# A hybrid decoder trunk: products of the joint tiles moved in the orders of A, D and C, and C's weight sums made on GpSimd in two halves

## The chip, the cores and the metric

The kernel runs on one core of a Trainium2 chip. The metric is the device time of one execution, in microseconds. Five engines work side by side and meet by semaphores: TensorE (PE in the rows; PEld is its weight load), VectorE (DVE), ScalarE (ACT), GpSimd (POOL) and SyncE (SP), which issues every DMA here. All numbers are float32 unless a row says otherwise.

## What is computed

Two layers, each with four groups of eight heads that share one input and one output projection: A (attention with a forget decay), B (latent attention), C (attention on the top 256 keys of an indexer) and D (a window of 128 keys with sinks). Each group's output is multiplied by a SiLU gate.

```python
def hybrid_layer(x, ...):
    h = split_cols(x @ w_in)
    out_a = causal_dense_attention(qa, ka, va, key_valid, HEAD_DIM ** -0.5, decay)
    out_b = mla_attention(h['b_cq'], h['b_ckv'], h['b_kr'], ...)
    out_c = dsa_sparse_attention(...)
    out_d = sliding_window_sink_attention(...)
    mixed = jnp.concatenate([
        out_a * jax.nn.silu(h['a_g']), out_b * jax.nn.silu(h['b_g']),
        out_c * jax.nn.silu(h['c_g']), out_d * jax.nn.silu(h['d_g'])], axis=-1)
    y = mixed @ w_out
    return layer_norm(ALPHA * x + y, ln_g, ln_b)
```

The change touches only how the columns of `x @ w_in` for a gate and for the queries of the next pair are made (`a_g` with the next `a_q`, and the same for D and C), and when.

## The kernel before

**Pairs and steps.** A plan (class `Plan`) writes one list of items, and each engine walks the list and does its part of each. In a layer the heads of A, D, B and C go two at a time: four pairs each, numbered p = 0 to 3. A pair has nine steps, one for each block of 128 queries, from the last block (step 0, 1040 keys) to the first (step 8, 16 keys; layer 1, the last, leaves it out). In a step `pair()` puts, in this order: the near keys of the step (GpSimd, only C), the scores (TensorE, L1634) with VectorE's maxima (L2279), the reciprocal and the normalisation of the step before (VectorE L2291, GpSimd L2425 to L2432), the value product of an earlier pair of blocks (L1678), the transposes of the probabilities of two steps before in two halves (TensorE L1661, copied out by ScalarE L1886), and the exponentials (ScalarE L1873). Work for later pairs is laid between: `put(idx, work)` adds to step `idx`, the first work stands before the second half of the transposes (in D all stand behind it), the rest behind it; `put(idx, nothing)` takes that first place. `by_side(idx, work)` is for work that TensorE has no part in. `TOP_RATE` says how many instructions of C's top-k search VectorE does at each place.

**The joint tiles.** A gate tile G and a query tile Q of the next pair are made together by seven half-size products, P1 to P7, each for two halves of the columns (j = 1, 0) (TensorE, L1589, x4 in the program and x8 in the trace). P1 and P2 read G's weights alone. P6, P7, P5 and P3 read sums of weights S2, S3, S1, S4, which item `ws7` makes by four additions of 128x512, on GpSimd (L2363) in A and D and on VectorE (L2217) in C; they wait for both tiles' loads. P7, P6, P5 and P4 read input sums T3, T2, T1, T4; in C's pair 0 VectorE makes T3 (L2222). P2 adds onto P1's bank and P3 onto P5's, so those pairs share a bank. VectorE takes the products out (L2182 P2, L2189 P6, L2192 P7, L2195 P5, L2198 P3, L2201 P4 and others), ScalarE P1 (L1829) and P2's tanh (L1833). The weights lie in `w_ring`, two tiles deep; a tile is loaded when the tile two before it is done with. In A three products of 348 columns of the next pair's keys (L1572) are laid in steps 0 to 2.

**Banks.** Scores use two pairs of banks in turn. `p_bank` is the fifth bank; `next_bank` is the first bank of the pair that the next step's scores use first; `this_bank` is of the pair that this step's last scores lie in. A product waits until its bank is free, and the next user waits until it is taken out.

Of the kernel before, what the change touches and what calls it, by code (L numbers as in the profile page):

```python
# [7 lines left out]
ALU = mybir.AluOpType  # L8
# [8 lines left out]
NP = NH // 2  # L17
# [46 lines left out]
W_SUMS = ["S3", "S1", "S2", "S4"]  # L64
X_SUMS = [("T1", 0, 4), ("T3", 0, 4), ("T2", 0, 4), ("T4", 0, 2), ("T4", 2, 4)]
# [6 lines left out]
TOP_RATE = {"A": [[2, 2], [2, 1], [2, 2], [1, 1], [1, 1, 1], [1, 1, 1], [1, 1, 1], [1, 1, 1], [1, 1]],  # L72
            "D": [[1, 1], [1], [1, 1], [1, 0, 1], [1, 1], [1, 2], [3, 1, 1], [3, 1, 1], [3, 1, 1]],
# [175 lines left out]
class Plan:  # L249
# [131 lines left out]
    def unit(self, l, br, p):  # L381

        to, at = (br, p + 1) if p + 1 < NP else ("D", 0)
        wg = self.open("G", br, p)
        wq = self.open("AQ" if to == "A" else "Q", to, at)
        u = self.take("unit")
# [16 lines left out]
        def sums():  # L403
            self.add("ws7", on="dve" if br == "C" else "pool", **base)
# [333 lines left out]
    def joined(self, l, br, p, put, by_side):  # L738
# [6 lines left out]
        def one(idx, m, j, bank):  # L745
            put(idx, lambda: product(m, j, bank()))
# [8 lines left out]
        if br == "A":  # L755
            one_of_keys = lambda idx, work: put(idx, lambda: work(bank=next_bank))
            for idx, work in enumerate(keys):
                one_of_keys(idx, work)
            one(0, "P1", 1, p_bank)
            one(1, "P2", 1, p_bank)  # L760
            one(2, "P1", 0, p_bank)
            by_side(3, sums)
            put(3, nothing)
# [13 lines left out]
        elif br == "D":  # L777
# [10 lines left out]
            one(3, "P4", 1, this_bank(0))  # L788
            one(4, "P3", 1, p_bank)
            one(4, "P5", 0, this_bank(1))  # L790
            one(4, "P4", 0, this_bank(0))
            put(5, lambda: product("P3", 0, self.free_bank(1)))
# [4 lines left out]
        else:  # L797
            if p == 0:
                by_side(2, lambda: self.x_sums(l, True, "T3", 0, 4, on="dve"))
            by_side(1, sums)  # L800
            for idx in (0, 1, 7):
                put(idx, nothing)
            for idx, m, j, bank in ((0, "P1", 1, p_bank), (1, "P2", 1, p_bank), (2, "P6", 1, next_bank),
                                    (2, "P1", 0, p_bank), (3, "P7", 1, next_bank), (3, "P2", 0, p_bank),
                                    (4, "P6", 0, next_bank), (4, "P5", 1, p_bank), (5, "P7", 0, next_bank),
                                    (5, "P3", 1, p_bank), (6, "P4", 1, next_bank), (6, "P5", 0, p_bank),
# [93 lines left out]
def build(nc, t_in, out):  # L900
# [10 lines left out]
    with ctx:  # L911
# [978 lines left out]
        def _(dve):  # L1890
# [75 lines left out]
            for it in items:  # L1966
# [241 lines left out]
                elif kind == "ws7" and it["on"] == "dve":  # L2208
                    for wt in (it["wg"], it["wq"]):
                        dve.wait_ge(w_ld[wt % 2], 16 * (wt // 2 + 1))  # L2210
                    dve.wait_ge(S["max_done"], end_of[(l, "B", NP - 1)])
                    dve.wait_ge(S["pj_full"], it["upto"]["pj"])
                    n = len(W_SUMS) * it["u"]
                    for name, one, other, op in (("S3", "A11", "A21", ALU.subtract), ("S1", "A21", "A22", ALU.add),
                                                 ("S2", "S1", "A11", ALU.subtract), ("S4", "A12", "S2", ALU.subtract)):
                        n += 1
                        dve.tensor_tensor(part_of_w(it, name), part_of_w(it, one), part_of_w(it, other), op  # L2217
                                          ).then_inc(S["w_sum"], 1)
                        dve.wait_ge(S["w_sum"], n)
# [85 lines left out]
        def _(pool):  # L2305
# [13 lines left out]
            for it in items:  # L2319
# [32 lines left out]
                elif kind == "ws7" and it["on"] == "pool":  # L2352
# [3 lines left out]
                    pool.wait_ge(S["pv_done"], 2 * it["upto"]["pv"])  # L2356
                    if it["br"] == "A":
                        pool.wait_ge(S["fall_st"], 16 * NB * (l + 1))
                    n = len(W_SUMS) * it["u"]
                    for name, one, other, op in (("S3", "A11", "A21", ALU.subtract), ("S1", "A21", "A22", ALU.add),  # L2360
                                                 ("S2", "S1", "A11", ALU.subtract), ("S4", "A12", "S2", ALU.subtract)):
                        n += 1
                        nc.gpsimd.tensor_tensor(part_of_w(it, name), part_of_w(it, one), part_of_w(it, other), op  # L2363
                                                ).then_inc(S["w_sum"], 1)
                        pool.wait_ge(S["w_sum"], n)
# [163 lines left out]
```

## Time and profile before

| | us |
|---|---|
| median of 3 runs | 2827.75 (2826.92 to 2831.2) |
| the profiled execution, its own time | 2827.66 |
| its span in the profile | 2825.8 |
| TensorE busy | 2741.4 (97%) |
| VectorE busy | 1772.1 (63%) |
| ScalarE busy | 1061.0 (38%) |
| GpSimd busy | 804.0 (28%) |
| granted clock of TensorE, mean | 0.996 |

Times in the profile are from the start of the span. A group's idle time is that of its engine just before it, with the one that ended it. Matmuls are pipelined and their ends are modelled, so a busy TensorE still hides small gaps. The first layer takes about the first 1440 us.

### The profile page before, as it was taken

To read this page: it belongs to the slowest core of one execution; us is meant where nothing else is said; L and a number is where in the kernel's file an instruction comes from. 1 tells how busy PE (TensorE), PEld (TensorE's weight loads), DVE (VectorE), ACT (ScalarE), POOL (GpSimd) and SP (SyncE) were. 2 spreads that over 40 slices of the span, in tenths; PEclk is the share of its full clock that TensorE was granted. 3 is DMA by queue.
4 is the path that set the end of the run, shared out by engine and by line. 5 is a ranking of instruction groups with operands and counts; after the bars stand their busy time and mean duration, and the time that the engine had idled before them with its cause. 6 is when DMAs were issued, how large, how long until landed. Compare 5 with 4: busy or idle time off the path is not lost. (4 is left out here: it accounts for less than half of the span.)

```text
span 2825.8 us, 41425 instructions
## 1 busy us (share of the span) xinstructions
PE 2741.4 (97%) x13882; PEld 1708.2 (60%) x13882; DVE 1772.1 (63%) x4495; ACT 1061.0 (38%) x3094; POOL 804.0 (28%) x1443
## 2 busy tenths in 40 slices
PE   8999999999999999999999999999999999999998
PEld 6446777666566666744464467776665666676443
DVE  4546777777798545365535367777687874543664
ACT  4333444344455445510032334443435553445000
POOL 1202444222132445510002034332322224545000
PEclk9999999999999999999999999999999999999999
DMA  5101111111101011142220011112111101211521
GB/s 205 53 24 47 46 46 35 66 40 61 40 18 35 22 55 67 57 159 81 99 85 15 27 43 46 48 34 72 33 63 40 33 18 35 81 33 51 174 83 45
DMA packets 92872, 163.42 MB, mean 58 GB/s; under 512 B 11696, under 2 KB 67648, under 8 KB 90872
## 3 DMA queue, kind: packets, MB, share of 16 engines
q1 hardware_dynamic: 92664, 160.77, 17.6%
q8 instruction: 116, 1.90, 0.3%
q14 instruction: 92, 0.75, 0.1%
HBM read 126.53 MB, written 32.08 MB: 56 GB/s over the span
## 5 line engine op out<-in xcount | busy, mean ns | idle before, releaser
L1572 PE MATMUL ps_s<-xT,w_ring 128*128 128x348 f32 (+4 forms) x1696 | 540.1, 470 | 14.5 <-DVE small L2279 9.6
L1886 ACT ACTIVATE arena<-ps_t 16x32 f32<-16x32 f32 (+3 forms) x1048 | 368.6, 374 | 469.5 <-PE ps_t L1661 412.4
L1572 PEld LDWEIGHTS ps_s<-xT,w_ring 128*128 128x128 f32 x1696 | 312.9, 190 | 214.9 <-issue 90.0
L1873 ACT ACTIVATE arena<-arena,small 128x1040 f32<-128x1040 f32 (+8 forms) x544 | 371.8, 683 | 153.3 <-DVE small L2279 153.1
L1913 DVE MAX8 small<-score 128x8 f32<-128x1040 f32 (+5 forms) x360 | 333.4, 926 | 6.4
L2429 POOL TENSOR_SCALAR strips<-arena,small 128x16 f32<-128x16 f32 x384 | 113.5, 296 | 770.4 <-DVE small L2291 770.4
L1915 DVE MATCH_REPLACE8 score<-small,score 128x1040 f32<-128x1040 f32 (+5 forms) x360 | 328.8, 913 | 0.0
L1661 PE MATMUL ps_t<-ident,arena 128*128 128x128 f32 (+1 forms) x2016 | 305.2, 278 | 9.1 <-ACT arena L1886 8.1
L1634 PE MATMUL ps_s<-feat 64*128 64x272 f32 (+12 forms) x1680 | 296.3, 453 | 6.0 <-DVE gate L2198 3.1
L2432 POOL TENSOR_SCALAR arena<-arena,small 128x1024 f32<-128x1024 f32 (+7 forms) x384 | 293.0, 763 | 0.0
L1661 PEld LDWEIGHTS ps_t<-ident,arena 128*128 128x128 f32 (+1 forms) x2016 | 226.2, 140 | 109.8 <-issue 63.3
L1678 PE MATMUL ps_o<-arena 128*64 128x256 f32 (+5 forms) x2752 | 262.1, 335 | 11.3 <-ACT arena L1886 10.3
L1541 PE MATMUL ps_s<-arena,xT 128*128 128x512 f32 (+1 forms) x768 | 263.1, 497 | 2.3 <-ACT squares L1781 1.6
L1678 PEld LDWEIGHTS ps_o<-arena 128*64 128x64 f32 (+1 forms) x2752 | 181.6, 136 | 127.5 <-issue 60.8
L1634 PEld LDWEIGHTS ps_s<-feat 64*128 64x128 f32 (+1 forms) x1680 | 137.7, 182 | 112.5 <-issue 82.1
L1541 PEld LDWEIGHTS ps_s<-arena,xT 128*128 128x128 f32 x768 | 128.8, 193 | 120.6 <-issue 120.6
L2151 DVE SCALAR_TENSOR_TENSOR score<-arena,small,score 128x1040 f32<-128x1040 f32 (+6 forms) x98 | 116.5, 1198 | 128.0 <-ACT arena L1858 121.7
L2425 POOL TENSOR_SCALAR arena<-arena,small 128x256 f32<-128x256 f32 (+2 forms) x160 | 66.5, 426 | 321.7 <-DVE small L2291 320.5
L1589 PE MATMUL ps_s<-xT,w_ring 128*128 128x260 f32 (+1 forms) x640 | 153.0, 385 | 1.8 <-ACT feat L1829 1.4
L1589 PEld LDWEIGHTS ps_s<-xT,w_ring 128*128 128x128 f32 x640 | 117.0, 191 | 20.0 <-issue 4.2
L2329 POOL TENSOR_SCALAR small<-small 128x1 f32<-128x1 f32 (+1 forms) x26 | 6.1, 233 | 412.6 <-issue 340.5
L2301 DVE SCALAR_TENSOR_TENSOR mixg<-ps_o,gate 128x256 f32<-128x256 f32 (+1 forms) x144 | 56.3, 391 | 105.3 <-PE ps_o L1678 104.9
(295 smaller groups left out, 3760.5 us busy)
## 6 DMA issues: line engine op xcount, KB each, us to landing
w_ring<-in_w_feat SPq DMA_DIRECT2D x78, 512.0 KB, 3.6
mixed<-mixg SPq DMA_DIRECT2D x128, 128.0 KB, 1.7
score<-resid SPq DMA_DIRECT2D x16, 512.0 KB, 5.4
feat<-mixed SPq DMA_DIRECT2D x16, 512.0 KB, 6.3
arena<-in_w_out SPq DMA_DIRECT2D x4, 1536.0 KB, 8.0
resid<-score SPq DMA_DIRECT2D x9, 512.0 KB, 3.0
cT<-falls SPq DMA_DIRECT2D x8, 520.0 KB, 5.2
feat<-falls SPq DMA_DIRECT2D x8, 520.0 KB, 5.7
```

The costliest lines, as they stand in the source:

```text
L1541: mm = pe.matmul(ps_s[0:M, bank, 0:n], xT[:, k, cols], wv[:, k, :], start=(k == 0), stop=(k == KT - 1))
L1572: mm = pe.matmul(ps_s[:, bank, 0:w], w_ring[:, wt % 2, k, :], xT[:, k, c0:c0 + w], start=(k == 0), stop=(k == KT - 1))
L1589: mm = pe.matmul(ps_s[:, bank, 0:w], w_of[:, k, :], part_of_x(l, PART_OF_X[m], k, k + 1)[:, 0, w * j:w * j + w], start=(k == 0 and m not i ...
L1634: mm = pe.matmul(score_bank(ch, e)[0:M, 0:ch["w"]], q[r:r + HD, qc], k[r:r + HD, k0 + ch["c0"]:k0 + ch["c0"] + ch["w"]], start=True, stop= ...
L1661: mm = pe.transpose(ps_t[0:w, tg % 2, c * BLK:c * BLK + M], p_row(it, h, k0, w), ident[0:M, 0:M])
L1678: mm = pe.matmul(ps_o[HD * e:HD * e + HD, at:at + w], v_of(br, p, e, kb, rows), arena[0:rows, src:src + w], start=(j == 0), stop=(j == len ...
L1873: nc.scalar.activation(p, p, ACT.Exp, scale=-1.0, bias=nm[:, e:e + 1], accum_out=psums[0:M, st % 4, e:e + 1]).then_inc(S["exp_done"], 1)
L1886: a = nc.scalar.activation(dst, src, ACT.Copy)
L1913: dve.max(top8, seen).then_inc(S["top_step"], 1)
L1915: dve.match_replace(seen, top8, seen, TAKEN).then_inc(S["top_step"], 1)
L2151: dve.scalar_tensor_tensor(sc, src, w, sc, ALU.mult, ALU.add).then_inc(S["acc_done"], 1)
L2432: nc.gpsimd.tensor_scalar(p, p, inv, 1.0, ALU.mult, ALU.mult).then_inc(S["nrm_done"], 1)
```

## The change

In A the keys' first product goes behind P1 in step 0, into another bank, and P2 of step 3 goes before the second half of the transposes. In D P5 and P3 of half 0 move up and P4 moves back, with other banks. In C P3 of step 7 goes before the second half of the transposes, P5 and P4 of step 6 change places, and the sums of weights are made on GpSimd: S3 and S1 in step 0, S2 and S4 in step 1. The sums, the products and the loads are otherwise the same ones.

```diff
-TOP_RATE = {"A": [[2, 2], [2, 1], [2, 2], [1, 1], [1, 1, 1], ...
-            "D": [[1, 1], [1], [1, 1], [1, 0, 1], [1, 1], [1, 2], ...
+TOP_RATE = {"A": [[1, 1, 2], [2, 1], [2, 2], [1, 1], [1, 1, 1], ...
+            "D": [[1, 1], [1], [1, 1], [1, 0, 1], [1, 0, 1], [1, 2], ...
-        def sums():
-            self.add("ws7", on="dve" if br == "C" else "pool", **base)
+        def sums(names=W_SUMS):
+            self.add("ws7", names=names, **base)
         if br == "A":
-            one_of_keys = lambda idx, work: put(idx, lambda: work(bank=next_bank))
-            for idx, work in enumerate(keys):
-                one_of_keys(idx, work)
             one(0, "P1", 1, p_bank)
+            put(0, lambda: keys[0](bank=this_bank(0)))
+            put(1, lambda: keys[1](bank=next_bank))
+            put(2, lambda: keys[2](bank=next_bank))
             one(1, "P2", 1, p_bank)
             one(2, "P1", 0, p_bank)
             by_side(3, sums)
-            put(3, nothing)
             one(3, "P2", 0, p_bank)
...
             one(3, "P7", 0, next_bank)
             one(3, "P5", 1, p_bank)
-            one(3, "P4", 1, this_bank(0))
+            one(3, "P5", 0, this_bank(0))
+            one(4, "P3", 0, next_bank)
             one(4, "P3", 1, p_bank)
-            one(4, "P5", 0, this_bank(1))
-            one(4, "P4", 0, this_bank(0))
-            put(5, lambda: product("P3", 0, self.free_bank(1)))
+            one(4, "P4", 1, this_bank(0))
+            one(5, "P4", 0, p_bank)
...
-            by_side(1, sums)
-            for idx in (0, 1, 7):
+            put(0, lambda: sums(W_SUMS[:2]))
+            put(1, lambda: sums(W_SUMS[2:]))
+            for idx in (0, 1):
                 put(idx, nothing)
...
-                                    (5, "P3", 1, p_bank), (6, "P4", 1, next_bank), (6, "P5", 0, p_bank),
+                                    (5, "P3", 1, p_bank), (6, "P5", 0, p_bank), (6, "P4", 1, this_bank(0)),
                                     (7, "P3", 0, p_bank)):
...
-                elif kind == "ws7" and it["on"] == "pool":
+                elif kind == "ws7":
                     for wt in (it["wg"], it["wq"]):
                         pool.wait_ge(w_ld[wt % 2], 16 * (wt // 2 + 1))
                     pool.wait_ge(S["pj_full"], it["upto"]["pj"])
-                    pool.wait_ge(S["pv_done"], 2 * it["upto"]["pv"])
+                    if it["br"] == "C":
+                        pool.wait_ge(S["max_done"], end_of[(l, "B", NP - 1)])
+                    else:
+                        pool.wait_ge(S["pv_done"], 2 * it["upto"]["pv"])
...
+                    for name in it["names"]:
+                        one, other, op = W_SUM_OF[name]
                         nc.gpsimd.tensor_tensor(part_of_w(it, name), part_of_w(it, one), part_of_w(it, other), op
                                                 ).then_inc(S["w_sum"], 1)
-                        pool.wait_ge(S["w_sum"], n)
+                        pool.wait_ge(S["w_sum"], len(W_SUMS) * it["u"] + W_SUMS.index(name) + 1)
```

VectorE's own part for `ws7`, four additions with a wait after each, is taken out.

GpSimd, from the start of step 0 in C's last joint pair of layer 1, before the change (near,score is the near keys' sum, arena,small the normalisation):

```order
L2411 TENSOR_TENSOR feat<-near,score 128x256 x3
L2411 TENSOR_TENSOR arena<-near,score 128x256
L2429 TENSOR_SCALAR strips<-arena,small 128x16
L2432 TENSOR_SCALAR arena<-arena,small 128x1024
L2429 TENSOR_SCALAR strips<-arena,small 128x16
L2432 TENSOR_SCALAR arena<-arena,small 128x1024
L2411 TENSOR_TENSOR feat<-near,score 128x256 x2
```

The same place after the change (every line number below the removed code is lower):

```order
L2402 TENSOR_TENSOR feat<-near,score 128x256 x2
L2354 TENSOR_TENSOR feat<-w_ring 128x512
L2354 TENSOR_TENSOR w_ring<-w_ring 128x512
L2402 TENSOR_TENSOR feat<-near,score 128x256
L2402 TENSOR_TENSOR arena<-near,score 128x256
L2420 TENSOR_SCALAR strips<-arena,small 128x16
L2423 TENSOR_SCALAR arena<-arena,small 128x1024
L2420 TENSOR_SCALAR strips<-arena,small 128x16
L2423 TENSOR_SCALAR arena<-arena,small 128x1024
L2354 TENSOR_TENSOR feat<-w_ring 128x512
L2354 TENSOR_TENSOR feat<-w_ring,feat 128x512
L2402 TENSOR_TENSOR feat<-near,score 128x256 x2
```

S3 and S1 now stand ahead of step 1's near keys, and S2 and S4 ahead of step 2's.

TensorE, step 0 of A's pair 1 in layer 0, from the scores of 512 columns to the scores of step 1, before:

```order
L1634 MATMUL ps_s<-feat 128x512 x4
L1572 MATMUL ps_s<-xT,w_ring 128x348 x8
L1661 MATMUL ps_t<-ident,arena 128x128 x2
L1657 MATMUL ps_t<-ident,strips 48x128
L1589 MATMUL ps_s<-xT,w_ring 128x260 x4
L1634 MATMUL ps_s<-feat 128x456 x4
```

and after:

```order
L1636 MATMUL ps_s<-feat 128x512 x4
L1591 MATMUL ps_s<-xT,w_ring 128x260 x4
L1663 MATMUL ps_t<-ident,arena 128x128 x2
L1659 MATMUL ps_t<-ident,strips 48x128
L1574 MATMUL ps_s<-xT,w_ring 128x348 x8
L1636 MATMUL ps_s<-feat 128x456 x4
```

P1 (the 260 columns) and the keys' product (348 columns) changed places around the transposes.

TensorE, step 7 of C's last joint pair in layer 1, before (xT,feat is P3, ps_o the value product):

```order
L1634 MATMUL ps_s<-feat 128x144 x2
L1661 MATMUL ps_t<-ident,arena 128x128 x3
L1657 MATMUL ps_t<-ident,strips 48x128
L1661 MATMUL ps_t<-ident,arena 128x128 x3
L1657 MATMUL ps_t<-ident,strips 48x128
L1589 MATMUL ps_s<-xT,feat 128x256 x4
L1678 MATMUL ps_o<-arena 64x256 x6
```

and after:

```order
L1636 MATMUL ps_s<-feat 128x144 x2
L1663 MATMUL ps_t<-ident,arena 128x128 x3
L1659 MATMUL ps_t<-ident,strips 48x128
L1591 MATMUL ps_s<-xT,feat 128x256 x4
L1663 MATMUL ps_t<-ident,arena 128x128 x3
L1659 MATMUL ps_t<-ident,strips 48x128
L1680 MATMUL ps_o<-arena 64x256 x6
```

P3 moved in between the two halves of the transposes, and the value product stands right behind the second.

## Rows read from the trace of the kernel before

**Rows 1.** The page's first part: busy us (share of the span) and instructions.

```profile
PE 2741.4 (97%) x13882; PEld 1708.2 (60%) x13882; DVE 1772.1 (63%) x4495; ACT 1061.0 (38%) x3094; POOL 804.0 (28%) x1443
```

**Rows 2.** Waits of TensorE: waiting line, releaser, us in total, times, longest us.

```profile
PE ps_s L1589 <- DVE small L2279: 12.6, 6, 2.2
PE ps_s L1572 <- DVE small L2279: 9.6, 10, 1.6
PE ps_t L1661 <- ACT arena L1886: 8.1, 14, 0.8
PE ps_s L1634 <- DVE gate L2198: 3.1, 6, 0.5
```

**Rows 3.** Timeline, C pair 2, layer 1: start us, us, instruction [idle before <-releaser].

```profile
2514.68 0.33 SPq L1277 DMA_DIRECT2D w_ring<-in_w_feat  x1
...
2523.38 0.28 POOL L2429 TENSOR_SCALAR strips<-arena,small 128x16 f32<-128x16 f32 x1 [7.85 <-DVE small L2291]
2523.52 0.69 DVE L2217 TENSOR_TENSOR feat<-w_ring 128x512 f32<-128x512 f32 x1
...
2523.64 1.55 POOL L2432 TENSOR_SCALAR arena<-arena,small 128x1024 f32<-128x1024 f32 x1
...
2526.01 1.09 PE L1661 MATMUL ps_t<-ident,arena 128*128 128x128 f32 x8
...
2528.02 0.42 DVE L2182 SCALAR_TENSOR_TENSOR gate<-gate,ps_s 128x256 f32<-128x256 f32 x1
...
2529.31 1.97 PE L1589 MATMUL ps_s<-vw,feat 128*128 128x256 f32 x8 [2.20 <-DVE small L2279]
```

**Rows 4.** Timeline, C pair 1, layer 0: steps 0 to 2.

```profile
1059.63 1.40 POOL L2411 TENSOR_TENSOR feat<-near,score 128x256 f32<-128x256 f32 x2
...
1061.83 0.48 DVE L2279 CUSTOM_DVE_ANT_0 arena<-ps_s,feat,small 128x256 f32<-128x256 f32 x1
...
1068.82 1.99 PE L1589 MATMUL ps_s<-vw,feat 128*128 128x260 f32 x8 [1.98 <-DVE small L2279]
```

**Rows 5.** Timeline, C pair 0, layer 0: T3 on VectorE in step 2.

```profile
1012.51 2.32 DVE L2222 TENSOR_TENSOR vw<-xT 128x2080 f32<-128x2080 f32 x1
1012.62 2.35 POOL L2429 TENSOR_SCALAR strips<-arena,small 128x16 f32<-128x16 f32 x1 [1.71 <-DVE small L2291]
...
1014.74 0.42 DVE L2189 TENSOR_TENSOR gate<-ps_s,feat 128x260 f32<-128x260 f32 x1
...
1015.52 1.37 PE L1634 MATMUL ps_s<-feat 64*128 64x400 f32 x8
```

**Rows 6.** Groups of GpSimd by form: count, busy us, mean ns.

```profile
L2432 POOL TENSOR_SCALAR arena<-arena,small 128x1024 f32<-128x1024 f32 x48 | 59.1, 1232 | 0.0
...
L2363 POOL TENSOR_TENSOR arena<-w_ring 128x512 f32<-128x512 f32 x28 | 35.8, 1278 | 7.8 <-DMA w_ring<-in_w_feat 5.8 <-issue 0.7
```

**Rows 7.** Timeline, A pair 1, of both layers, and the first load's landing (last number, us).

```profile
303.28 0.33 SPq L1277 DMA_DIRECT2D w_ring<-in_w_feat  x1
...
306.67 4.92 PE L1572 MATMUL ps_s<-xT,w_ring 128*128 128x348 f32 x16 [0.82 <-DVE small L2279]
...
w_ring<-in_w_feat SPq DMA_DIRECT2D x1, 512.0 KB, 3.7
...
1710.20 0.33 SPq L1277 DMA_DIRECT2D w_ring<-in_w_feat  x1
...
1714.28 4.92 PE L1572 MATMUL ps_s<-xT,w_ring 128*128 128x348 f32 x16 [0.76 <-DVE small L2279]
```

**Rows 8.** Timeline, TensorE: A step 3 (pair 1), C step 7 (last joint pair).

```profile
336.06 1.22 PE L1661 MATMUL ps_t<-ident,arena 128*128 128x128 f32 x7 [0.40 <-ACT arena L1886]
...
2508.58 0.33 PE L1661 MATMUL ps_t<-ident,arena 128*128 128x128 f32 x1 [0.82 <-ACT arena L1886]
```

**Rows 9.** Stretch 2469 to 2475 (then busy PE, PEld, DVE, ACT, POOL; clock; DMA), and P6 there.

```profile
2469.00:2475.00 6.00, 4.73 (x18) 3.98 (x19) 3.24 (x15) 1.59 (x4) 4.29 (x7) 0.72 0.16 59
...
2470.27 3.39 PE L1589 MATMUL ps_s<-vw,feat 128*128 128x256 f32 x8 [2.20 <-DVE small L2279]
```

More of the change, by code:

```diff
@@ L64 @@
 W_SUMS = ["S3", "S1", "S2", "S4"]
+W_SUM_OF = {"S3": ("A11", "A21", ALU.subtract), "S1": ("A21", "A22", ALU.add), "S2": ("S1", "A11", ALU.subtract),
+            "S4": ("A12", "S2", ALU.subtract)}
 X_SUMS = [("T1", 0, 4), ("T3", 0, 4), ("T2", 0, 4), ("T4", 0, 2), ("T4", 2, 4)]
@@ L70 @@
 PAIRS = [(6, 5), (4, 3), (2, 1)]
-TOP_RATE = {"A": [[2, 2], [2, 1], [2, 2], [1, 1], [1, 1, 1], [1, 1, 1], [1, 1, 1], [1, 1, 1], [1, 1]],
-            "D": [[1, 1], [1], [1, 1], [1, 0, 1], [1, 1], [1, 2], [3, 1, 1], [3, 1, 1], [3, 1, 1]],
+TOP_RATE = {"A": [[1, 1, 2], [2, 1], [2, 2], [1, 1], [1, 1, 1], [1, 1, 1], [1, 1, 1], [1, 1, 1], [1, 1]],
+            "D": [[1, 1], [1], [1, 1], [1, 0, 1], [1, 0, 1], [1, 2], [3, 1, 1], [3, 1, 1], [3, 1, 1]],
             "D3": [[3]] * 9, "B": [[4]] * 8 + [[5]], "C": [[0]] * 9}
@@ L2207, in _ @@
                                              ).then_inc(S["low_done"], 1)
[L2208 to L2219, printed above, removed]
                 elif kind == "xs" and it["on"] == "dve":
@@ L2355, in _ @@
                     pool.wait_ge(S["pj_full"], it["upto"]["pj"])
-                    pool.wait_ge(S["pv_done"], 2 * it["upto"]["pv"])
+                    if it["br"] == "C":
+                        pool.wait_ge(S["max_done"], end_of[(l, "B", NP - 1)])
+                    else:
+                        pool.wait_ge(S["pv_done"], 2 * it["upto"]["pv"])
                     if it["br"] == "A":
                         pool.wait_ge(S["fall_st"], 16 * NB * (l + 1))
[L2359 to L2362, printed above, removed]
+                    for name in it["names"]:
+                        one, other, op = W_SUM_OF[name]
                         nc.gpsimd.tensor_tensor(part_of_w(it, name), part_of_w(it, one), part_of_w(it, other), op
                                                 ).then_inc(S["w_sum"], 1)
-                        pool.wait_ge(S["w_sum"], n)
+                        pool.wait_ge(S["w_sum"], len(W_SUMS) * it["u"] + W_SUMS.index(name) + 1)
                 elif kind == "nz":
```

## The prediction

> **What bounds the kernel now.** Read first the busy time of each engine [rows 1]: TensorE is busy for 2741.4 of 2825.8 us, so all that a change of order can give back lies in the 84 us between its instructions. Read next what TensorE waited for [rows 2]. Four lines bear on this change: 12.6 us in six waits before products of line 1589 and 9.6 us in ten before those of line 1572 (both until VectorE's maxima had freed a bank), 8.1 us in fourteen before transposes (until ScalarE had copied the earlier ones out), and 3.1 us in six before scores (until VectorE had taken a product out). That is 33.4 us. Then read each place in the timeline: who is late there, and who comes next once it is not.
>
> **A, step 3, eight pairs.** Before, the second half of the transposes stands right behind the first and waits 0.40 us for ScalarE's copy [rows 8]; that product P2 came behind both. Now P2 (1.9 us of TensorE) stands between them. Its bank was emptied one step earlier, so nothing delays it, and 1.9 us cover the 0.40. Next in line are the scores and then the value product, 1.1 us behind the transposes; the first copy is done by then. 8 x 0.40 = **-3.2 us**.
>
> **C, step 7, six pairs.** The same move with P3, where the wait is 0.82 us [rows 8]; 8 x 0.40 and 6 x 0.82 are the 8.1 us of [rows 2]. What stood behind the transposes was P3, and now it is the value product, which reads the copies. In layer 0 a small score product lies between: all 0.82 goes. In layer 1 step 8 has no scores, and ScalarE needs some 0.2 us after the last transpose of the first group: I keep 0.6. 3 x 0.82 + 3 x 0.6 = **-4.3 us**.
>
> **D, steps 3 to 5, six pairs.** The product in step 5 sat in a bank of the next scores, which waited for VectorE to empty it, 3.1 us in six [rows 2]. Now P4 is in step 5, in the bank that no scores of D use, and the other products have at least one more product behind them before their bank is wanted. Nobody is late next: **-3.1 us**. The loads issued behind P4 move by one step, with some 20 us to spare. The product moves in C's step 6 and the changed counts of top-k steps cost nothing: no wait stands there, and VectorE is idle at those places.
>
> **A, step 0, eight pairs.** Here the wait is for the bank, 0.82 us at 306.67 [rows 7]; ten such waits are the 9.6 us of [rows 2], two of them in step 1, which stay. Now P1 goes first, into a bank that is free at once. But P1 reads other weights: those of the gate tile, whose load is issued only when the last product of the pair before is done, at 303.28, and lands 3.7 us later, at 307.0 [rows 7]. Until now this landing was hidden by the key product. So P1 starts at about 307.05 instead of 306.67: +0.4 us, and +0.4 and +0.2 in the two pairs after it. In layer 1 the scores come 0.7 us later against the load: issued at 1710.20, landed at 1713.9, key product before at 1714.28 [rows 7]: -0.3, -0.3, -0.1. In the first pair of each layer the wait was 1.65 us, and P1 fills part of it before the key product waits for the last maximum: -0.5 each. Sum **-0.7 us**, where the waits alone are 9.6 less 1.5, some 8 us.
>
> **C's weight sums.** Removed: four additions on VectorE in step 1, six times. In the last of these pairs they run from 2523.52 until VectorE can go on at 2528.02, and hold back the maxima that free the bank of the next product, P6: TensorE is through with its transposes at 2527.1 and waits 2.20 us, until 2529.31 [rows 3]. Added: the same four on GpSimd, where a 128x512 addition takes 1.28 us, 1.35 with its own semaphore [rows 6], two in step 0 and two in step 1. Each pair of them stands ahead of the additions for the next step's nearest keys ("near"), of 0.7 us each, for which VectorE's maxima wait.
>
> Layer 1: the weights are issued at 2514.68 and land at 2518.3; GpSimd is idle there for 7.85 us [rows 3], so S3 and S1 end at 2521.0 and near at 2522.4, in time. The normalisation of step 0 starts at 2523.38. With VectorE's additions beside it, one 128x1024 instruction of it took 1.55 us [rows 3]; the mean of all 48 is 1.232 [rows 6], and 12 at about 1.57 leave 1.12 for the rest. Without them the four instructions end at 2526.1, S2 at 2527.4. So P6 starts 1.9 us earlier, now waiting 0.3 for GpSimd. S4 and near then hold VectorE's last maxima of step 2 at the time they had before, which costs TensorE nothing in pairs 1 and 2: -1.9 each. In pair 0 VectorE also makes the input sum T3 (2.3 us) in step 2, before it takes P6 out of a bank that the scores of step 3 need: TensorE waits there for what it won, -0.3.
>
> Beside the waits of pairs 0 and 1 of layer 1 the clock fell. From 2469 to 2475 the mean granted is 0.72, and P6 takes 3.39 us instead of 1.97 [rows 3, 9]: that is the 1.2 GHz level, after a wait of 2.2 us. Up to the next scores each of the two falls cost 1.7 us. With waits of 0.3 there I take both back: -3.4.
>
> Layer 0: here the pair before has a step 8, and its normalisation waits for the maxima of step 0. S3 can start only at 1059.63, where near was until now [rows 4]. Near then ends at 63.1 and 63.8 where VectorE wanted it at 61.83 and 62.24; the maxima, the normalisation, S2 (at 68.6) and P6 follow 1.6 us late. P6 starts at 1068.6 against 1068.82: -0.2, in two pairs. In pair 0 the delay runs on through T3: VectorE took P6 out at 1014.74, and the scores started at 1015.52 [rows 5]; now it takes it out at 1016.4 and they start at 1016.85: +1.3.
>
> Sum: 2 x -1.9 - 0.3 - 3.4 + 2 x -0.2 + 1.3 = **-6.6 us**, half of what stands in the waits and the clock (12.6 + 3.4). The bounds: -16 if GpSimd hid all, 0 if it hid nothing.
>
> That the normalisation goes back to 1.12 us rests on the rows: GpSimd's 128x16 instruction took 2.35 us beside VectorE's 2.32 us T3, which began just before it [rows 5], against 0.28 [rows 3]. The Trainium skill, SBUF — State Buffer, section "Who interferes with whom", states this: a VectorE instruction with two SBUF inputs and a GpSimd instruction that reads SBUF contend for one shared port, and the second waits. The trace agrees. By that rule the removal frees GpSimd; without it S2 would end 0.9 us later and the term would be about -4 instead of -6.6. The rule speaks against the change where a sum meets a two-input instruction of VectorE; the 56 such sums that GpSimd makes in A and D kept a mean of 1.28 us [rows 6], so I charge nothing.
>
> **Rivals.**
> 1. *GpSimd hides everything.* If in layer 0 S2 too were there when TensorE comes, the C term is -16.0 and the sum -27.3: 2800.4 us. For it: GpSimd is idle 7.85 us ahead of step 0 in layer 1. Against it: in layer 0 that idle time ends only with VectorE's reciprocal.
> 2. *C gives all back.* The waits move from the bank to S2 and near, and the clock falls as before. Left are 3.2 + 4.3 + 3.1 + 0.7 = 11.3: 2816.4 us. For it: in layer 0 my own working leaves nothing.
> 3. *GpSimd becomes the bound of C's first steps.* If all four additions (5.4 us) came onto the path behind the normalisation in all six pairs, that is +32 us less 11.3: 2849 us, slower. It decides once P6 is held for more than 2.2 us by S2, that is once the two additions and near take more than 4 us longer than worked out. The 1.9 us found in layer 1 speak against it.
> 4. *The weights land late.* With P1 of A's step 0 0.8 us behind the landing worked out in each pair, 6 us go back: 2816, within the range.
> That the change does not do what it says is excluded by the order of instructions shown above.
>
> **How the numbers follow.** -3.2 - 4.3 - 3.1 - 0.7 - 6.6 = -17.9. The profiled execution took 2827.66 us (span 2825.8), the median of the runs shown is 2827.75, so they stand together: 2827.66 - 17.9 = 2809.8, say **2810 us**. Chances: the forecast (2804 to 2815) 0.58, everything hidden 0.12, C or A's step 0 giving it back 0.18, GpSimd the bound 0.04, and 0.08 for waits or clock falls not seen here that leave 2818 to 2832. The range that holds 8 in 10 is 2802 to 2819. A measurement of this kernel tells about 0.2% (5.7 us) from no change; faster by that (under 2822) 0.89, within it 0.07, slower 0.04.
>
> **What would show it.** In the profile after: no wait of 0.40 or 0.82 us before line 1661's transposes in A and C; no wait of 0.5 for VectorE before D's scores; in A's step 0 P1 released by the load of w_ring; before P6 a wait of about 0.3 us for GpSimd in layer 1 and 1.6 to 1.8 in layer 0; about 1.5 us before the scores of step 3 in both pairs 0; a clock of 1.00 from 2400 to 2500. The prediction is wrong in the C term if P6 is still released by VectorE, and in A's step 0 if P1 starts without waiting.

## The result and the profile after

Four runs of the changed kernel took 2804.64 us in the median (2803.32 to 2808.38), four of the kernel before 2827.34. The ratio is 0.9921, with a 95% interval of 0.9905 to 0.9937, so the gain is 22.7 us. In a later series the changed kernel took 2807.77 (2805.86 to 2809.33, five runs) against 2825.98, ratio 0.9932 (0.9918 to 0.9945): 18.2 us. The forecast was 17.9 us and 2810 us, with a range of 2802 to 2819 that holds both medians.

The profiled execution has a span of 2801.6 us, 24.2 less than before. The page's first part, in answer to [rows 1]:

```profile
PE 2731.7 (98%) x13882; PEld 1707.1 (61%) x13882; DVE 1749.5 (62%) x4471; ACT 1062.7 (38%) x3094; POOL 823.6 (29%) x1467
```

Twenty-four instructions have gone from VectorE to GpSimd, at 19.6 us more of busy time. TensorE has the same instructions and is yet busy for 9.7 us less: part of the gain never stood in a wait. 6.7 of it lie in the stretches where the clock fell in the kernel before and did not here; most of the rest is A's step 3. The waits of TensorE, in answer to [rows 2] (the lines of the changed kernel are two higher, 1591 for 1589):

```profile
PE ps_s L1591 <- DVE small L2269: 6.5, 6, 1.6
PE ps_s L1591 <- DMA w_ring<-in_w_feat: 5.5, 7, 1.2
PE ps_s L1636 <- DVE gate L2191: 3.0, 2, 1.5
PE ps_s L1574 <- DVE small L2269: 2.1, 4, 0.8
```

The waits before the transposes and those before D's scores are gone. The 12.6 us before P6 are 6.5, the 9.6 us before A's key products are 2.1, and two new lines stand there: P1 in A now waits for its weights, and the scores of step 3 in C's pairs 0 for VectorE.

To find where the time went, take an instruction that both kernels issue at the same place of the program. The weight loads serve well: there are 78 in each trace, and each is issued when a product has been done. The distance between two such loads, before less after, is what a stretch gave:

| stretch | forecast, us | by the loads, us |
|---|---|---|
| A step 3, 8 places | 3.2 | 6.9 |
| C step 7, 6 places | 4.3 | 4.4 |
| D, 6 pairs | 3.1 | 2.9 |
| A step 0, 8 places | 0.7 | 1.2 |
| C's weight sums, clock there included | 6.6 | 5.8 |
| clock at the two ends of D | none | 3.4 |
| sum | 17.9 | 24.6 |

A is split with experiments 1 and 3. The rows give 0.4 us more than the 24.2 of the span; the rest is at its two ends, before the third load and behind the last, and no part of the change. Two rows are off, and they are what the experiments had to explain: A's step 3 gave twice the forecast, and 3.4 us came from two places that the change does not touch.

**A, step 3.** Timeline of TensorE, pair 1 (start us, us, instruction). First before, beside [rows 8], then after:

```profile
334.56 0.98 PE L1661 MATMUL ps_t<-ident,arena 128*128 128x128 f32 x7
...
337.22 1.92 PE L1589 MATMUL ps_s<-xT,w_ring 128*128 128x260 f32 x8
339.07 1.16 PE L1634 MATMUL ps_s<-feat 64*128 64x264 f32 x8
```

```profile
333.73 0.98 PE L1663 MATMUL ps_t<-ident,arena 128*128 128x128 f32 x7
334.55 0.27 PE L1659 MATMUL ps_t<-ident,strips 128*48 128x128 f32 x1
334.66 1.92 PE L1591 MATMUL ps_s<-xT,w_ring 128*128 128x260 f32 x8
336.41 0.93 PE L1663 MATMUL ps_t<-ident,arena 128*128 128x128 f32 x7
...
337.38 1.16 PE L1636 MATMUL ps_s<-feat 64*128 64x264 f32 x8
```

From the first transposes to the scores it was 4.51 us, now it is 3.65: 0.86, not the 0.40 of the wait. The same seven transposes that took 1.22 us behind the wait now take 0.93. The rest is overlap: a group that need not wait begins some 0.15 us before the modelled end of the one ahead of it (334.66, where the row ahead ends at 334.55 + 0.27), one that waits does not.

**A, step 0.** The load of pair 1 is issued at 302.12 and P1 now waits 1.12 us, for that load:

```profile
305.81 2.02 PE L1591 MATMUL ps_s<-xT,w_ring 128*128 128x260 f32 x8 [1.12 <-DMA w_ring<-in_w_feat]
```

**C, step 7.** The value product behind the transposes, in pair 1 of layer 0, then of layer 1:

```profile
1102.04 1.88 PE L1680 MATMUL ps_o<-arena 128*64 128x256 f32 x20 [0.17 <-ACT arena L1888]
...
2488.44 1.88 PE L1680 MATMUL ps_o<-arena 128*64 128x256 f32 x20 [0.31 <-ACT arena L1888]
```

The wait of 0.82 us is gone, and these new ones of 0.17 and 0.31 us stand in all six places.

**C's sums.** Timeline of pair 2 of layer 1, beside [rows 3], and of pair 1 of layer 0, beside [rows 4]:

```profile
2502.94 1.12 POOL L2423 TENSOR_SCALAR arena<-arena,small 128x1024 f32<-128x1024 f32 x1
2504.03 1.27 POOL L2354 TENSOR_TENSOR feat<-w_ring 128x512 f32<-128x512 f32 x1
2504.96 0.08 DVE L2269 DVE_READ_ACCUMULATOR2_ANT small<- 128x1 f32 x1
2505.51 1.97 PE L1591 MATMUL ps_s<-vw,feat 128*128 128x256 f32 x8 [0.64 <-DVE small L2269]
```

```profile
1062.20 1.27 POOL L2354 TENSOR_TENSOR feat<-w_ring 128x512 f32<-128x512 f32 x1
...
1063.67 1.99 PE L1591 MATMUL ps_s<-vw,feat 128*128 128x260 f32 x8 [1.64 <-DVE small L2269]
```

The instruction of L2354 in both is S2. It ends at 2505.30 and 1063.47, and P6 starts 0.21 and 0.20 us later; VectorE's last maximum ended at 2505.04 in the first. The rows name VectorE all the same. Experiment 4 settles which it was. In C's pairs 0 T3 now stands ahead of VectorE's taking out of P6, and the scores of step 3 wait:

```profile
1011.33 1.38 PE L1636 MATMUL ps_s<-feat 64*128 64x400 f32 x8 [1.51 <-DVE gate L2191]
```

**The clock.** From 2469 to 2475, 0.72 before [rows 9], the mean granted clock is 1.00 (columns as in that group):

```profile
2469.00:2475.00 6.00, 6.00 (x36) 4.68 (x35) 2.49 (x12) 3.32 (x10) 0.97 (x3) 1.00 0.02 4
```

At the end of D in layer 0 both kernels have the same wait, and only the kernel before has a fall behind it. Before, then after, then the changed kernel in a second profile:

```profile
742.36 1.09 PE L1678 MATMUL ps_o<-arena 128*64 128x256 f32 x12 [3.25 <-ACT arena L1886]
743.38 3.71 PE L1607 MATMUL ps_s<-cT,vw 128*128 128x348 f32 x6
```

```profile
738.48 1.09 PE L1680 MATMUL ps_o<-arena 128*64 128x256 f32 x12 [3.30 <-ACT arena L1888]
739.50 2.02 PE L1609 MATMUL ps_s<-cT,vw 128*128 128x348 f32 x6
```

```profile
737.80 1.97 PE L1680 MATMUL ps_o<-arena 128*64 128x256 f32 x12 [3.31 <-ACT arena L1888]
739.70 3.84 PE L1609 MATMUL ps_s<-cT,vw 128*128 128x348 f32 x6
```

2.02 us is the 2.4 GHz level and 3.84 nearly twice that, the 1.2 GHz level. The same kernel with the same wait has once no fall and once one that costs 2.7 us.

### The profile page after: what moved, and what is told of

Same layout as the page of the kernel before. It is cut to its first block and busy times, and to the rows that moved or that the text cites. A ratio compares the mean times of both kernels' runs of the same rounds, so it can differ in the third digit from the quotient of the medians.

```text
span 2801.6 us, 41444 instructions
## 1 busy us (share of the span) xinstructions
PE 2731.7 (98%) x13882; PEld 1707.1 (61%) x13882; DVE 1749.5 (62%) x4471; ACT 1062.7 (38%) x3094; POOL 823.6 (29%) x1467
```

## The experiments

### 1. A's step 3 alone

```diff
--- before
             by_side(3, sums)
-            put(3, nothing)
             one(3, "P2", 0, p_bank)
```

> The kernel before with one edit: in A's step 3 the product P2 stands between the two halves of the transposes (eight places). The prediction said 8 x 0.40 = -3.2 us. The profile after shows 0.86 to 0.88 us at each place: 0.40 of wait, 0.30 because the second half of the transposes ran in 1.33 instead of 1.03 us, and 0.16 because work that follows without a wait overlaps what stands before it. Theory 1, all of this belongs to the move alone: 8 x 0.87 = -6.9 us, 2820.4 us, and the second half takes 0.93 us per row instead of 1.22. Theory 2, the rest comes from other parts of the change: -3.2 us, 2824.1 us. On the clock: in the profile after, two falls of the granted clock, behind the waits of 3.3 us before the value product at the end of D (at 743 and 2146 us before), are gone (1.65 us each) though nothing there is changed. If these falls belong to the order of work, they are there as in the kernel before; if they differ from one execution to the next, they may be missing here.

Measured: 2820.11 us (11 runs) against 2827.67 (21 runs), ratio 0.9975 (0.9966 to 0.9984), -7.6 us. From the load at A's start to the first of D, layer 0 takes 276.76 us instead of 280.20 and layer 1 274.81 instead of 278.27: 6.9 us for eight places. The second half of the transposes takes 0.93 us. Theory 1 holds: all of it belongs to this move, and the interval of the ratio, 4.5 to 9.6 us, leaves out the 3.2 of theory 2. In the profile the clock fell behind four of the six waits before P6, at one end of D and at the start of layer 1, so neither as many nor all at the places of the kernel before.

### 2. C's sums alone

```diff
--- before
-            by_side(1, sums)
+            put(0, lambda: sums(W_SUMS[:2]))
+            put(1, lambda: sums(W_SUMS[2:]))
             for idx in (0, 1, 7):
                 put(idx, nothing)
```

> The kernel before with C's weight sums on GpSimd, two in step 0 and two in step 1; all products stay where they were. Theory 1, the C term stands by itself: +1.3 in pair 0 of layer 0, -0.1 in its pairs 1 and 2, -1.9, -3.4 and -1.6 in the three pairs of layer 1 (the first two with 1.7 each of clock that no longer falls): -5.8 us, 2821.5 us. Theory 2, the clock in C recovered because of other parts of the change: the waits shorten but P6 runs at 1.2 GHz behind them as before: -2.4 us, 2825 us. The falls behind the waits of 3.3 us at the end of D are in the order before (3.3 us) or are a matter of the execution.

Measured: 2822.15 us against 2827.67, ratio 0.9982 (0.9974 to 0.9991), -5.5 us. Layer 0's pair 0 costs 1.4 us, its pairs 1 and 2 give 0.1 each, and no fall is left in C. The waits before P6 are those of the changed kernel:

```profile
PE ps_s L1592 <- DVE small L2270: 6.5, 6, 1.6
```

By the loads the six pairs gave 5.8 us. Theory 1 holds. One end of D has a fall, the other has none, and one stands at the start of layer 1.

### 3. A's step 0 put back

```diff
--- after
-TOP_RATE = {"A": [[1, 1, 2], ...
+TOP_RATE = {"A": [[2, 2], ...
...
-            one(0, "P1", 1, p_bank)
-            put(0, lambda: keys[0](bank=this_bank(0)))
-            put(1, lambda: keys[1](bank=next_bank))
-            put(2, lambda: keys[2](bank=next_bank))
+            one_of_keys = lambda idx, work: put(idx, lambda: work(bank=next_bank))
+            for idx, work in enumerate(keys):
+                one_of_keys(idx, work)
+            one(0, "P1", 1, p_bank)
```

> The changed kernel with A's step 0 put back: the key product first, then P1. Theory 1, worth of the move as the two profiles show it: in pairs 1 to 3 of layer 0 it cost 0.33, 0.32 and 0.40, in the first pairs and in layer 1 it gave 1.9: here +0.9 to +1.2 us against the changed kernel, 2805.7 us, with waits of 0.8 us for VectorE before the key product in place of 1.1 for the load. Theory 2, the waits of 0.8 come on top (8 x 0.8): +6 us, 2811 us.

Measured: 2810.4 us (2804.67 to 2811.9). By the loads, A takes 276.75 us in layer 0, where the changed kernel has 277.40, and 274.80 in layer 1, where it has 272.93. So the move costs 0.65 in layer 0 and gives 1.87 in layer 1, 1.2 in all: theory 1. Two more profiles of the changed kernel (experiment 5) give 0.8 and 1.1 us, since P1 follows the landing of its weights, which differs a little each time. The median alone would fit theory 2: it lies 2.6 to 5.8 us over the changed kernel's two. But this profile has falls at both ends of D, 2.7 us each, and one at the start of layer 1, which the first profile of the changed kernel has not, so it is the loads that decide.

### 4. S2 one step earlier

S2 was S1 - A11, with S1 = A21 + A22. With S3 = A11 - A21 it is also A22 - S3, and can then be made right behind S3, in step 0.

```diff
--- after
-W_SUMS = ["S3", "S1", "S2", "S4"]
+W_SUMS = ["S3", "S2", "S1", "S4"]
-             ... "S2": ("S1", "A11", ALU.subtract),
+             ... "S2": ("A22", "S3", ALU.subtract),
```

> The changed kernel with the second and third weight sums exchanged: S2 is made as A22 - S3 directly behind S3, in C thus already in step 0, and S1 goes with S4. The profile after names VectorE as releaser of P6 in C (1.64 us in layer 0, 0.44 to 0.64 in layer 1), but P6 starts 0.20 us after S2 ends on GpSimd, and 0.35 to 0.45 after VectorE's last maximum. Theory 1, S2 is what comes last: the waits fall to about 1.3 in layer 0 and to 0.1 to 0.2 in layer 1, the rest being VectorE's: 3 x 0.3 + 3 x 0.4 = -2.1 us, 2802.5 us. Theory 2, VectorE comes last as the row says: the waits stay, no difference.

Measured: 2806.37 us (2804.24 to 2807.89). P6 now waits 0.5 us in layer 0 and not at all in layer 1, further down than theory 1 had it, and VectorE's work has not changed: S2 was what P6 waited for, and the rows' "DVE" was the wrong name. In layer 1 P6 even starts before VectorE has read out the last maximum of the scores ahead of it (pair 1):

```profile
2454.21 1.89 PE L1591 MATMUL ps_s<-vw,feat 128*128 128x256 f32 x8
2454.46 0.08 DVE L2269 DVE_READ_ACCUMULATOR2_ANT small<- 128x1 f32 x1
```

Pairs 1 and 2 became shorter by 0.4 (layer 0) and 0.7 to 0.9 us (layer 1). Both pairs 0 gained nothing, since the wait moved to the scores of step 3, and in layer 0 the clock fell there:

```profile
1012.00 2.56 PE L1636 MATMUL ps_s<-feat 64*128 64x400 f32 x8 [2.63 <-DVE gate L2191]
```

The median lies between the changed kernel's two (2804.64 and 2807.77): the run shows what P6 waited for, and no gain in the time.

### 5. The clock: both kernels again

> The changed kernel once more, for the clock. Its first profile shows no fall of the granted clock at the ends of D (both layers) and at the start of layer 1; the kernel before and four of its relatives show one at 10 of these 15 places, 1.6 to 2.8 us each, behind the same waits of TensorE. Theory 1, a fall behind a wait of over 2 us is drawn anew in each execution: this profile shows other places than the first (one to three falls), and its span lies 2 to 6 us above 2801.6. Theory 2, the change removed these falls: none again, span 2801 to 2803 us.

> The kernel before once more, for the clock. Its first profile shows falls at the ends of D in both layers and behind two of the six waits of 2.0 to 2.2 us in C. Theory 1, drawn anew: other places of the six in C, other ends of D, span 2820 to 2831 us by their number. Theory 2, tied to the kernel: the same four places and a span of 2825 to 2826 us.

> The changed kernel a third time, for the clock. The two profiles of the kernel before started within 0.04 us of each other (third weight load issued at 64.08 and 64.04) and had their four falls at the same places; the two of the changed kernel started 0.6 us apart (64.19 and 63.57) and had none and three. Theory 1, the places follow from the time since the start: a profile that starts near one of the two shows its places, another start shows others. Theory 2, falls are drawn anew each time whatever the start.

Measured: the kernel before has a span of 2825.6 us and its falls at the same four places as in its first profile. The changed kernel has spans of 2807.2 and 2805.4 us where the first had 2801.6, each with three falls: at both ends of D and at the start of layer 1, where the first has none (all profiles have falls in the first 20 us). So the two profiles of the kernel before fit "tied to the kernel", and the three of the changed one, with no, three and three falls, speak against it. The start may be what joins them: the third load was issued at 64.08 and 64.04 in the kernel before, at 64.19, 63.57 and 63.16 in the changed one. That was argued, not shown: the third profile of the changed kernel started near neither of the others and has the places of the second.

At the start of layer 1 no wait is longer than 1.25 us. The changed kernel, first profile and second:

```profile
1420.33 2.23 PE L1543 MATMUL ps_s<-arena,xT 128*128 128x144 f32 x16
```

```profile
1422.31 3.89 PE L1543 MATMUL ps_s<-arena,xT 128*128 128x144 f32 x16
```

What can be said is by count. In the profiles of this study, 14 with the two first ones, TensorE's 26 waits of 3.2 to 3.4 us at the ends of D had a fall behind 20, and the 30 waits of 2.0 to 3.1 us before P6 (kernels with S2 late or on VectorE's path) behind 18. Behind the waits of up to 1.64 us before P6 there was none, but at the start of layer 1 the clock fell in 8 of the 14. A fall cost 1.3 to 2.8 us, by the loads. (Over the first five kernels the ends of D and the start of layer 1 have 12 falls at 15 places, not the 10 that the first expectation names.)

### 6. T3 behind P6's taking out

```diff
--- experiment 4
-            if p == 0:
-                by_side(2, lambda: self.x_sums(l, True, "T3", 0, 4, on="dve"))
...
                 one(idx, m, j, bank)
+                if p == 0 and (idx, m) == (2, "P6"):
+                    put(2, lambda: self.x_sums(l, True, "T3", 0, 4, on="dve"))
```

> The kernel with S2 made in step 0, and in pair 0 of C VectorE now takes P6 out of its bank before it makes T3, not after it. With S2 early alone, P6 waits 0.5 in layer 0 and not at all in layer 1, but in both pairs 0 the scores of step 3 wait 2.6 and 2.1 us for VectorE (1.5 before) and in the other pairs of layer 0 0.6. Theory 1, these waits are T3's: they fall to about 0.6 and 0, so that C is some 4 us shorter than with S2 alone and 7 shorter than in the changed kernel; 2799 us. Theory 2, behind T3 stands VectorE's late work for the nearest keys, and T3 behind it now delays P7 or the maxima by as much: no gain beyond the 2.9 us of S2.

Measured: 2804.14 us (2800.4 to 2805.14), where the changed kernel had 2807.77 in the same series. The scores' wait in layer 0 fell from 2.63 (experiment 4) to 0.59, but T3 came out elsewhere. In layer 0 it started second beside a normalisation, took 2.98 us instead of 2.31, and P7 waited for the maxima behind it. Layer 0, then layer 1:

```profile
1009.31 2.98 DVE L2212 TENSOR_TENSOR vw<-xT 128x2080 f32<-128x2080 f32 x1
...
1013.43 1.99 PE L1591 MATMUL ps_s<-vw,feat 128*128 128x260 f32 x8 [1.49 <-DVE small L2269]
```

```profile
2398.67 3.04 POOL L2423 TENSOR_SCALAR arena<-arena,small 128x896 f32<-128x896 f32 x1
...
2401.77 0.98 PE L1663 MATMUL ps_t<-ident,arena 128*128 128x128 f32 x7 [1.61 <-POOL arena L2423]
```

In layer 1 T3 started first: a normalisation of 1.01 us takes 3.04 beside it, and the transposes wait for it. Theory 2 is nearer: pairs 0 became 0.45 and 0.67 us shorter than in the changed kernel and, by the loads, all six pairs 2.0 us in all, where theory 1 had 7. In layer 1's pairs 1 and 2 the gain of experiment 4 is missing in this profile (24.33 and 24.51 us from load to load against 23.64 and 23.63); in one of them, pair 1, S3 started 4.5 us behind the issue of its weights instead of 3.8.

### 7. A's step 0 by layer, and a rotation moved

```diff
--- experiment 6
-            one(0, "P1", 1, p_bank)
-            put(0, lambda: keys[0](bank=this_bank(0)))
+            if l == 0 and p:
+                put(0, lambda: keys[0](bank=next_bank))
+                one(0, "P1", 1, p_bank)
+            else:
+                one(0, "P1", 1, p_bank)
+                put(0, lambda: keys[0](bank=this_bank(0)))
...
-                for idx, step in ((5, 0), (6, 1), (6, 2), (7, "dup")):
+                for idx, step in ((5, 0), (5, 1), (6, 2), (7, "dup")):
```

> The same with two more edits at other places, to be told apart by place in the trace. (a) In A's step 0 of layer 0, pairs 1 to 3, the key product goes first again, everywhere else P1: the waits of 1.1 us for the load become 0.8 for VectorE, -1.1 us. (b) At the end of D the second of VectorE's three rotation instructions (1.24 us each) moves one step up, ahead of the maxima of the step before. Theory 1: the wait of 3.3 us before the value product hangs on the two rotation instructions that stand ahead of the last maxima: it falls to about 2.1 in both layers, -2.5 us, 2795.5 us in all. Theory 2: the wait hangs on ScalarE or GpSimd and stays 3.3 us, or the step before gets the 1.2 us; 2798 us.

Measured: 2801.82 us (2801.3 to 2804.38), ratio to before 0.9913 (0.9899 to 0.9927). By the loads edit (a) gave 0.33, 0.33 and 0.40 us, 1.05 in all. Edit (b) gave nothing: the wait fell to 2.46 us in layer 0 and 2.59 in layer 1, and a new one of 0.59 stands a step ahead, for the maxima that the rotation now holds.

```profile
730.65 1.96 PE L1540 MATMUL ps_s<-vw,cT 128*128 128x512 f32 x4 [0.59 <-DVE small L2273]
...
737.21 1.09 PE L1684 MATMUL ps_o<-arena 128*64 128x256 f32 x12 [2.46 <-ACT arena L1892]
```

The stretch from the load before to the load after takes 53.62 us, 53.63 in the first profile of the changed kernel: theory 2, with the step before getting what the end of D lost.

### 8. T3 in two halves

```diff
--- experiment 7, the rotation as it was
-                if p == 0 and (idx, m) == (2, "P6"):
-                    put(2, lambda: self.x_sums(l, True, "T3", 0, 4, on="dve"))
...
+            if p == 0:
+                by_side(0, lambda: self.x_sums(l, True, "T3", 0, 2, on="dve"))
+                by_side(1, lambda: self.x_sums(l, True, "T3", 2, 4, on="dve"))
...
```

The rest makes VectorE do the named half and P7 wait for both.

> S2 in step 0, P1 or key product first in A as in the run before, and T3 in pair 0 of C made by VectorE in two halves, behind the maxima of steps 0 and 1, where VectorE idles 1.0 and 1.6 us, instead of in one piece of 2.3 us in step 2. As one piece it held the scores of step 3 (1.5 us in the changed kernel), and with P6 taken out ahead of it it held P7 (1.49 us in layer 0) or, through GpSimd's normalisation beside it, the transposes (1.61 us in layer 1). Theory 1, T3 is simply longer than any gap behind it: as two halves of 1.2 us in these gaps it costs nothing, pairs 0 become as long as pairs 1 and 2 apart from their other keys, -1.5 us in each layer against the kernel with S2 and T3 moved: 2798 to 2800 us. Theory 2, the halves meet GpSimd's sums and normalisation there and hold S3 or the maxima of step 1: the wait turns up before P6 in pair 0, no gain.

Measured: 2801.65 us (2800.06 to 2804.39), ratio 0.9911 (0.9897 to 0.9924), the same as experiment 7. In layer 0 the second half met the normalisation:

```profile
1001.66 2.10 POOL L2429 TENSOR_SCALAR arena<-arena,small 128x1024 f32<-128x1024 f32 x1
...
1003.82 1.76 PE L1668 MATMUL ps_t<-ident,arena 128*128 128x128 f32 x8 [1.09 <-POOL arena L2429]
```

P6 then ran at the low clock (2.98 us instead of 1.99), behind waits of only 0.68 and 1.09 us. That pair took 30.25 us from load to load, 30.09 in the changed kernel: without the fall it would be some 1.4 less. In layer 1 the scores of step 3 still wait 1.12 us for VectorE, and pair 0 gained 0.7 over the changed kernel, like pair 1, but nothing over experiment 6 (27.24 us against 27.30). So theory 2 has the result there, no gain, though not the place: the wait stands before the scores and not before P6. In layer 0 the gain was lost to the fall. Experiments 7 and 8 are the fastest versions of the study.

### 9. All four sums behind the first normalisation

```diff
--- after
-            put(0, lambda: sums(W_SUMS[:2]))
-            put(1, lambda: sums(W_SUMS[2:]))
-            for idx in (0, 1):
-                put(idx, nothing)
+            put(0, nothing)
+            put(0, nothing)
+            put(1, lambda: sums())
+            put(1, nothing)
```

> The changed kernel with all four of C's weight sums on GpSimd behind the normalisation of step 0, instead of two ahead of it and two behind. It tests the rival that GpSimd can become the bound. By the rows S2 then ends 2.65 us later against the normalisation, which in layer 0 itself comes up to 1.6 us earlier because near is no longer late. Theory 1: P6 waits 2.7 us in layer 0 (+1.1 each) and 3.1 in layer 1 (+2.65 each), and near in step 2 comes late by as much: +11 us, and with the clock falling behind such waits up to 10 us more: 2816 to 2826 us. Theory 2, the order on GpSimd matters little since it is idle for 4 to 8 us ahead of these sums in layer 1: under +3 us.

Measured: 2821.79 us (2818.22 to 2826.52), ratio 0.9979 (0.9970 to 0.9988). P6 waits 2.9 to 3.0 us in layer 0 and 3.1 in layer 1, and the clock fell behind four of the six:

```profile
1066.55 1.26 POOL L2354 TENSOR_TENSOR feat<-w_ring 128x512 f32<-128x512 f32 x1
...
2465.25 3.75 PE L1591 MATMUL ps_s<-vw,feat 128*128 128x256 f32 x8 [3.13 <-issue]
```

Theory 1 holds. The placing of two sums ahead of the normalisation is worth 13 to 16 us (ratio 0.9979 against 0.9932 and 0.9921); by the loads the six pairs take 17.6 us more than in the first profile of the changed kernel, four falls included. The rival of GpSimd as the bound was a matter of one step, though its price of 2849 us was not reached.

### 10. The moves of products alone

```diff
--- after: C's sums back on VectorE
-            put(0, lambda: sums(W_SUMS[:2]))
-            put(1, lambda: sums(W_SUMS[2:]))
-            for idx in (0, 1):
+            by_side(1, sums)
+            for idx in (0, 1):
```

> The changed kernel with C's weight sums back on VectorE in step 1: all moves of products alone, the other half of e2. Theory 1, the parts add: A step 3 -6.9, A step 0 -1.2, D -2.9, C step 7 -4.4 = -15.4 us against the kernel before, 2811 to 2812.5 us; the six waits of 2.0 to 2.2 us before P6 stay, with the clock falling behind two to four of them. Theory 2, the parts share a gain (the moves ahead of C bring nothing while P6 waits so long): under -12 us, over 2815 us.

Measured: 2814.41 us against 2826.78, ratio 0.9957 (0.9944 to 0.9971), -12.4 us: between the two theories. The waits before P6 are 12.6 us as before, and in the profile the clock fell behind all six:

```profile
1123.17 3.55 PE L1588 MATMUL ps_s<-vw,feat 128*128 128x260 f32 x8 [1.98 <-DVE small L2278]
```

The kernel before had two of these. Outside C the loads keep the changed kernel's distances: in layer 0 277.39 us for A and 203.79 for D, against 277.40 and 203.79; only A in layer 1 takes 273.56, where three profiles of the changed kernel have 272.94 to 273.42. So in this profile the moves gave what they give there, and four more falls in C, less one at an end of D, of 1.6 us or so took some back: its span is 9.3 us under that of the kernel before. By place the parts add. How many falls the execution of the median had is not known, so that they account for the 3 us between it and the sum is argued, not shown. The moves in D and in C's step 7 had no run of their own; their rows rest on the loads.

## Why the prediction held, and where it did not

- **A, step 3: the mis-sized term.** The step was "8 x 0.40 = -3.2 us", the wait as its row has it. It measured 0.86 a place, 6.9 us in both the changed kernel and experiment 1. The wait's row leaves out the slower transposes behind it (1.22 instead of 0.93) and the lost overlap (some 0.15). Why seven transposes take longer behind a wait no run shows.
- **C, step 7.** 0.81 us three times in layer 0 and 0.66 three times in layer 1, 4.4 against 4.3. Part of this agreement is luck. Before the value product a wait of 0.17 us stands in layer 0, where the prediction had none, and one of 0.31 in layer 1, where it had some 0.2; some 0.15 us of overlap that it did not count came back at each place and made up for both.
- **D.** 1.2 us in layer 0 and 1.6 in layer 1, 2.9 against 3.1. Of the 0.4 between the layers 0.25 is the wait before a value product near the end of D in layer 0, 1.09 us instead of 0.84.
- **A, step 0.** 0.65 us lost in layer 0 and 1.9 won in layer 1, 1.2 against 0.7. By pair, layer 0 had +0.3, +0.3 and +0.4 where +0.4, +0.4 and +0.2 were forecast, layer 1 -0.5, -0.7 and -0.3 where -0.3, -0.3 and -0.1 were, and the two first pairs -0.4 each instead of -0.5. That the landing of the gate's weights would eat the gain of layer 0 was the step that mattered: the waits alone had promised 8 us.
- **C's sums.** 5.8 against 6.6. In layer 1 2.0 (with a fall), 3.4 (with one) and 1.6 against 2.0, 3.6 and 1.9; in layer 0 +1.35 and twice -0.1 against +1.3 and twice -0.2. The instructions of the chain took what was worked out: the 128x1024 normalisation 1.119 us in the mean instead of the 1.232 of [rows 6], and the sums 1.27. Left out was that P6 starts 0.2 us after S2 has ended; in layer 1 it waits 0.44 to 0.64 us, not 0.3.
- **The clock** was forecast for C and came so in the profiles. What was not forecast is that the falls of the kernel before at the ends of D would be missing in the first profile. Two further profiles have them, and one more each at the start of layer 1. They are 3.4 us of the 24.2, and without them the profile gives 21.
- **The sum.** Place by place the change gives some 21 us against the 17.9 forecast, and A's step 3 is most of the difference. That the second series measured 18.2 is luck: in its profile of the changed kernel three falls cost some 6 us that the first does not have.
- **The signs named ahead.** The four waits named as going are gone; P1 waits for the load; the scores of step 3 wait 1.5 us in both pairs 0; P6 waits 1.64 us in layer 0 and 0.44 to 0.64 in layer 1. One sign was badly chosen: "wrong if P6 is still released by VectorE". The rows still say VectorE, and it is S2 (experiment 4).
- **The rivals.** GpSimd hid not everything: S2 held P6 in all six pairs. It could have become the bound: with its four sums in one place (experiment 9) 13 us or more were lost, with all four instructions still under 1.3 us each.

## What to carry to other kernels

A short wait of TensorE in the middle of a run of small instructions can be worth twice its row (0.86 us for 0.40 in A, but 0.98 less the new wait for 0.82 in C): compare start to start across the place, not the wait. When work moves to an idle engine, its place among that engine's other work decides: ahead of the link of the chain that cannot start yet, S3 and S1 cost nothing in layer 1, and behind it they made P6 wait 2.5 to 2.7 us longer there (experiment 9). And of waits for several things test the named one by making another earlier, since the name can be wrong.

## What was not expected of the hardware

- Behind waits of TensorE of 2.0 us and more the granted clock fell in 38 of the 56 places counted in experiment 5 (39 of 60 with the waits of 2.1 to 2.6 us that experiments 4 and 7 made elsewhere). Behind shorter ones it fell too: at the start of layer 1 in 8 of 14 profiles, behind 1.25 us, and once behind 0.68 and 1.09 us (experiment 8). Each fall cost 1.3 to 2.8 us. The same kernel had different places in different executions; single executions of one kernel lay up to 9.9 us apart (2822.92 to 2832.81). A profile of one execution so holds a few microseconds of chance.
- Of a VectorE instruction with two inputs in SBUF (T3) and a GpSimd instruction beside it the one that starts second takes longer. GpSimd's 128x896 normalisation took 3.04 us beside T3 against 1.01, and T3, where it came second, 2.98 against 2.27 to 2.32. The Trainium skill, SBUF — State Buffer, section "Who interferes with whom", says of such a pair that the second waits for the shared port; the trace agrees.
- The same wait of 3.2 to 3.4 us can pass without a fall (6 of 26).
